# Order of VectorE's gate adds and low splits in the seven-product feed-forward

### What does this kernel compute?

```python
def gated_conv_ffn(x, w_gate, w_up, conv_w, conv_b, w_down):
    g = jnp.einsum('bsd,df->bsf', x, w_gate)
    g = causal_dwconv3(g, conv_w) + conv_b
    up = jnp.einsum('bsd,df->bsf', x, w_up)
    return jnp.einsum('bsf,fd->bsd', jax.nn.silu(g) * up, w_down)
```

### Which lines change?

VectorE, in every period: the adds of the gate's right and left halves stand ahead of the low split for P7, no longer behind it. At the start of each layer's pairs: ScalarE makes the high copies of the first two products' weights ahead of the operand copy for P6 and of the plain tile's copy, and high and low part of P4's operand are made within the first period, not ahead of it.

```diff
@@ ScalarE, ahead of the first period
             plain_unit(7)
+            act_seventh(act, layer, 0, *ORDER[0])
+            act_seventh(act, layer, 0, *ORDER[1])
             act_x(act, layer, "p6")
             plain_hi(2)
-            act_seventh(act, layer, 0, *ORDER[0])
             tap(3)
-            act_seventh(act, layer, 0, *ORDER[1])
             act_x(act, layer, "p7")
             silu(3)
             act_seventh(act, layer, 0, *ORDER[2])
-            act_x(act, layer, "p4")
@@ ScalarE, period
                 if not carried:
+                    act_x(act, layer, "p4")
                     plain_hi(PLAIN - 1)
                     act_x(act, layer, "p3")
@@ VectorE, ahead of the first period
             dve_x(dve, layer, "p7")
             seventh_low(dve, layer, 0, *ORDER[2])
-            dve_x(dve, layer, "p4")
@@ VectorE, period
                 lo_ahead(i, fs, 2)
-                lo_ahead(i, fs, 3)
                 if not carried:
+                    dve_x(dve, layer, "p4")
                     plain_low(PLAIN - 1)
                     dve_x(dve, layer, "p3")
                 if carried:
                     add_gate_right(i, fs - 1)
                 if begun:
                     add_gate_left(i, fs)
+                lo_ahead(i, fs, 3)
                 if carried:
                     taps(i, fs - 1, bank(CONV_BANK + (fs - 1) % 2))
```

### What does the profiler show before the change?

One profiled execution on the slowest core, in us unless ns is written; L12 is line 12 of the kernel. 1 busy time (PEld: TensorE's weight loads), 2 busy tenths in 40 slices (PEclk: granted clock), 3 DMA queues, 4 the chain that ended last, 5 costly groups with the idle time before them and its releaser, 6 DMA issues.

```text
span 1761.4 us, 29505 instructions
## 1 busy us (share of the span) xinstructions
PE 1698.8 (96%) x9907; PEld 1479.0 (84%) x9907; DVE 1120.4 (64%) x1967; ACT 896.1 (51%) x1685; POOL 663.2 (38%) x735
## 2 busy tenths in 40 slices
PE   7999999999999999999989999999999989999998
PEld 6788889999878888888879999888788879999887
DVE  6677767777763334674598888433356698888332
ACT  6666766666652233433455666322363556666222
POOL 4555665655520001000256777011004277775000
PEclk9999999999999999999999999999999999999999
DMA  4112123233323334133364554433232455544332
GB/s 137 52 47 61 51 59 75 74 85 78 78 72 95 95 108 127 56 97 98 108 132 114 126 120 114 128 99 102 86 95 72 124 122 121 123 120 110 100 97 90
DMA packets 293265, 169.39 MB, mean 96 GB/s; under 512 B 13391, under 2 KB 282578, under 8 KB 293170
## 3 DMA queue, kind: packets, MB, share of 16 engines
q1 hardware_dynamic: 281714, 148.69, 29.6%
q0 software_dynamic: 11264, 19.15, 6.8%
q10 hardware_dynamic: 192, 0.33, 0.1%
HBM read 147.02 MB, written 2.16 MB: 85 GB/s over the span
## 4 chain that ended last, share of the span: by engine, by line
PE 64%; DVE 17%; issue 9%; ACT 7%; POOL 1%; DVEq 0%; ACTq 0%; DMA 0%; POOLq 0%
PE ps L411 38%; PE ps L2569 10%; DVE w_split L2629 4%; PE ps L1027 3%; PE ps L3053 2%; PE ps L877 2%; ACT w_split L2623 1%; DVE tmp L1370 1%; DVE w_split L368 1%; DVE arena_r L1375 1%; PE ps L890 1%; DVE ps L2894 1%; PE ps L856 1%; ACT tmp L1098 1%; PE ps L835 1%
## 5 line engine op out<-in xcount | busy, mean ns | idle before, releaser
L411 PE MATMUL ps<-arena_r,w_split 128*128 128x512 f32 x1854 | 425.2, 390 | 1.8 <-POOL w_split L366 1.5
L411 PEld LDWEIGHTS ps<-arena_r,w_split 128*128 128x128 f32 x1854 | 347.2, 188 | 77.1 <-POOL w_split L366 1.9
L411 PE MATMUL ps<-u,w_split 128*128 128x512 f32 x1641 | 400.6, 396 | 0.0
L368 DVE TENSOR_TENSOR w_split<-w_raw,w_split 128x1024 fp32r<-128x1024 f32 x149 | 182.3, 1224 | 297.4 <-ACT w_split L352 297.2
L352 ACT CAST w_split<-w_raw 128x1024 fp32r<-128x1024 f32 (+4 forms) x249 | 213.3, 874 | 305.9 <-PE ps L411 265.1
L411 PEld LDWEIGHTS ps<-u,w_split 128*128 128x128 f32 x1641 | 304.4, 189 | 63.3 <-issue 0.5
L2569 PE MATMUL ps<-xs_u,w_split 128*128 128x256 f32 x1728 | 229.0, 286 | 24.4 <-DVE tmp L2956 16.5
L2569 PEld LDWEIGHTS ps<-xs_u,w_split 128*128 128x128 f32 x1728 | 215.0, 192 | 32.5 <-DVE tmp L2956 14.9
L1978 POOL TENSOR_TENSOR tmp<-tmp 128x512 f32<-128x512 f32 x33 | 46.7, 1415 | 261.2 <-ACT tmp L1934 232.5
L1975 POOL COPY tmp<-tmp 128x512 f32<-128x512 f32 x5 | 3.2, 645 | 352.6 <-ACT tmp L1934 186.9
L366 POOL TENSOR_TENSOR w_split<-w_raw,w_split 128x256 fp32r<-128x256 f32 x168 | 123.0, 764 | 23.7 <-ACT w_split L352 23.7
(11 more groups left out here) (335 smaller groups left out, 2799.1 us busy)
## 6 DMA issues: line engine op xcount, KB each, us to landing
w_raw<-in_w_in_dram SPq DMA_DIRECT2D x118, 256.0 KB, 3.2
w_raw<-in_w_ffn_down_dram SPq DMA_DIRECT2D x64, 256.0 KB, 3.1
w_raw<-in_w_ffn_gate_dram SPq DMA_DIRECT2D x52, 256.0 KB, 3.3
w_raw<-in_w_ffn_up_dram SPq DMA_DIRECT2D x52, 256.0 KB, 3.1
w_raw_b<-in_w_ffn_up_dram SPq DMA_DIRECT2D x36, 256.0 KB, 3.9
w_raw_b<-in_w_ffn_gate_dram SPq DMA_DIRECT2D x36, 256.0 KB, 3.3
w_raw<-in_w_in_even_dram SPq DMA_DIRECT2D x32, 256.0 KB, 3.1
w_raw<-in_w_in_odd_dram SPq DMA_DIRECT2D x32, 256.0 KB, 3.2
```

Of the source, the lines that this page charges most:

```text
L368: ins = eng.tensor_tensor(lo, r, hi, ALU.subtract)
L411: last = pe.matmul(out_ap, w_tile(c, ws, k - n0), moving(k, ms), start=start and n == 0, stop=stop and n == len(total) - 1, skip_group_che ...
```

### How long did it take before?

| | before |
|---|---|
| median of 3 runs | 1761.76 us (1760.08 to 1763.84) |
| profiled execution: its own time | 1763.11 us |
| its span | 1761.4 us |
| PE busy | 1698.8 us (96%) |
| DVE busy | 1120.4 us (64%) |
| ACT busy | 896.1 us (51%) |
| POOL busy | 663.2 us (38%) |
| chain that ended last | PE 64%, DVE 17%, issue 9%, ACT 7% |
| mean granted clock | 0.996 |

### Faster or slower?

The edit cost 0.88% of the run time.

| | before | after |
|---|---|---|
| median | 1761.76 us | 1777.89 us (3 runs, 1776.05 to 1778.26) |
| ratio | 1 | 1.0088, 95% interval 1.0065 to 1.0111 |
| span of the profiled execution | 1761.4 us | 1776.2 us |
| PE, DVE, ACT, POOL busy | 96, 64, 51, 38% | 96, 65, 50, 37% |
| DVE busy | 1120.4 us | 1159.5 us |

What follows compares the result with a forecast made beforehand. TensorE was taken to set the time during the feed-forward pairs, with P5's product regularly stalled on VectorE's add. Gains of 21 us, less 4, plus 4, made 21 us: likeliest 1741 us, range 1733 to 1752.

Steps and rivals of the forecast that it cites:

- Step 1: Feed-forward pairs: gate adds ahead of P7's split let P5 follow P6 without a stall; 28 stalls, 21 us gained.
- Step 2: VectorE's low split for P7, at 1.78 us, ends just as P7's product wants it; 4 us taken off for late periods.
- Step 3: Rest of VectorE's work, P4's split included: unwritten assumption that it stays as it was; no term in the sum.
- The path to a slower kernel: Contention keeps P7's split at 1.78 us or more; P7's product stalls 0.6 to 0.8 us in 36 pairs: 1765 us; slower 0.03.
- Step 4: Each layer's first pair: earlier weight copies and P4's operand made later gain 2 us per layer, 4 in all.

### Why was the prediction wrong?

The forecast was 1741 us, a gain of 21 us; the kernel came to 1777.89 us, a loss of 16 us.

**The main cause of the outcome.** In the new order VectorE's low split for P4 arrives about 1.5 us into a back-to-back run of three GpSimd instructions (the low splits for P1 and P2 and the second sum), and waits until the run is over: 3.15 us where it took 1.02 us, and 0.69 us with nothing in its way. 32 of the 36 splits for P4 take over 2.8 us; before it were 2. The add of the up product's right half stands behind that split, so TensorE waits 30.0 us in 34 places ahead of P4's product. With the splits for P4 and P7 replaced, from the second period on, by operations of equal size that read one operand from PSUM and write zeros, and all of GpSimd's work in place, the changed kernel took 1733.3 us: 45 us less. The same replacement took 25 us off the old order (to 1737.3 us). The other 20 us are what these splits cost the new order more than the old: the 16 us of loss, and the 4 us by which the new order then leads. The replacement also leaves GpSimd undisturbed by VectorE; how much of the gains that is, no run separates.

The Trainium skill, in "SBUF — State Buffer", section "Who interferes with whom", says that a VectorE instruction with two inputs in SBUF contends with a GpSimd instruction that reads SBUF, and that one with at most one SBUF input, outside the two-port modes, does not. The traces agree: 3.15 us for the split with two SBUF inputs, 0.69 us with one of them in PSUM, beside the same GpSimd run. The Trainium skill, in "SBUF — State Buffer", section "Summary: rules for kernel authors", says that the second to issue is blocked until the first finishes. Here the measurement differs: the split was blocked past the instruction that was running when it came, through the following ones as well. With P4's split alone replaced, four of P7's splits took 4.83 to 4.92 us beside a run of three, and by the trace, whose spans of GpSimd are rough, they had even begun 0.26 to 0.34 us ahead of it.

**Step 1, the adds come in time and P5's stall goes: right.** The waits for the gate's right half, 16.5 us in 28 places, are gone. From the start of P6 to the start of P5 the periods became 20.1 us shorter in all, against 21 us forecast. With GpSimd's low splits and second sum cut to 16 columns, the new order beat the old one by 14 us (1730.4 against 1744.5); so the order by itself costs nothing, and what was won ahead of P5 was lost elsewhere.

**Step 2, the split for P7 becomes tight: wrong, in the harmless direction.** It was put at 1.78 us; it took 1.12 us, as it then began when GpSimd's third sum was more than half over, and ended 0.55 us after it. The 4 us taken off for it were not needed.

**Step 3, everything else on VectorE stays as it was: the step that failed.** It was never written down; the sum has no term for it, and so puts it at nothing. What the runs showed in its place: P4's split went from 1.02 to 3.15 us, and from the start of P2 to the start of P4 the periods became 31.4 us longer in all. 1.78 us against 0.7 us for one and the same shape was in the trace before the change, as were 1.02 us for P4's split and two splits above 3 us. The 1.78 us was in the stretch that the forecast was read from, the others elsewhere in the same trace. They said that the length of a split depends on what GpSimd does in that moment, so that moving VectorE's work by 1 us changes it. The prediction used 1.78 us as the price of the operation and named contention only as a risk for P7's split. The path to a slower kernel that it gave (P7's product late, 1765 us) named the right force and the wrong split.

**How 10.67 us became 11.25 us.** P1 to P4 is 2.87 us without a wait (1012.08 to 1014.95) and 4.00 us after (1013.44 to 1017.44): 1.13 us lost per period, against the 0.58 us won ahead of P5. The difference, 0.55 us, is nearly the whole lengthening of the period shown (0.58 us). From P3 to P3 the steady periods went from 10.7 to 11.5 us on average; the thirty of them lost 23.0 us, and the first periods gave 9.4 us of it back. From the first of the seven-product matmuls to the last, the layers took 200.5 and 203.0 us before and 208.2 and 208.9 us after, 13.6 us more in all, of 14.8 us by which the spans differ. By place: 31.4 us lost ahead of P4, 20.1 us won ahead of P5, 4.1 us won ahead of the layers' first P3, and 6.4 us lost between the other products.

**Step 4, 2 us per layer at the start of the pairs: right in the stretch, mostly lost behind it.** With the start alone changed, the way from the first product to the first P3 fell from 17.3 to 15.2 us in each layer, just the 2 us forecast, and the stretch behind it by 2.5 us more; some 1.7 us of that, an estimate, is a spell of 3.41 us at half the granted clock, which the kernel before had there in each layer. But the kernel took 1758.55 us, ratio 0.9988 (0.9977 to 1.0): up to 0.2%. In the first layer the rest went into longer periods right behind, where P4's splits met GpSimd's run again. With the splits for P4 and P7 replaced in both orders, the new one leads by 4.0 us, all of it ahead of the first P3: there the forecast 4 us come out. With the adds alone moved the kernel took 1779.02 us, so the start has no share in the loss.

**What keeps it going, read from the trace and not isolated.** P4's split also releases the next load of up weights, whose landing GpSimd waits for: 118.7 us of such waits after (61.3 and 57.4) against 69.2 us before (37.8 and 31.4). A late split makes the load and so GpSimd's run late, which meets the next P4 split again. With the adds alone moved the 15 long splits of the second layer all begin 1.36 to 1.49 us behind the start of GpSimd's run. No run here broke that loop by itself.

### What carries over to other kernels?

Where the same operation shows two durations, its price is not a constant: find what ran beside the long ones, and ask of every reordering which operations it shifts against that neighbour, also those that it doesn't touch. An operation of VectorE with both inputs in SBUF, ahead of something that TensorE waits for, should not stand beside a run of GpSimd work. Here one input in PSUM for two such operations was worth 25 us in the old order and 45 us in the new one, more than the place of the adds; whether breaking GpSimd's run would do as well, no run tried. A stall taken away in one place is only won if the next wait in the period has as much slack.

### What did the hardware show unexpectedly?

GpSimd's instructions, when none of them waits, start 1.25 us apart and last 1.57 us in the trace, so that each begins before the last has ended. VectorE's operation did not get in between them: it took 3.15 us with nearly two instructions to go and 4.35 us with all three, and ended 0.56 us after the last in all 32 long splits, against 0.69 us alone. Where GpSimd had waited for ScalarE just before (0.47 us), it got in after the running instruction (1.02 us). Why it gets in there and not in the run is not settled by these runs.
